# Squares of the token rows on ScalarE's own DMA queue, and chunk sums on GpSimd ahead of one TensorE column per tile

**Profiler page.** One profiled execution on the slowest core, in us unless ns is written; L12 is line 12 of the kernel. 1 busy time (PEld: TensorE's weight loads), 2 busy tenths in 40 slices (PEclk: granted clock), 3 DMA queues, 4 the chain that ended last, 5 costly groups with the idle time before them and its releaser, 6 DMA issues.

```text
span 620.9 us, 9109 instructions; the slowest of 8 cores (613.9 to 620.9 us)
## 1 busy us (share of the span) xinstructions
PE 591.8 (95%) x3436; PEld 461.4 (74%) x3436; DVE 338.5 (55%) x651; ACT 324.3 (52%) x641; POOL 164.4 (26%) x193
## 2 busy tenths in 40 slices
PE   5999899999999998999999998998989999999996
PEld 4788899999999876888888887998973333443631
DVE  3694645788698755645745645645540152654121
ACT  4565877787787736655645544746550212333100
POOL 0580000032112462740921912234341021110000
PEclk9999799999999999999999999999999999999999
DMA  8996788966666430103213024699999999999996
GB/s 216 319 288 194 230 240 262 295 203 207 206 200 207 137 106 1 69 0 94 77 32 105 35 67 138 198 307 325 306 302 321 338 316 305 332 333 315 329 336 210
DMA packets 37947, 131.94 MB, mean 212 GB/s; under 512 B 4240, under 2 KB 4496, under 8 KB 37904
## 3 DMA queue, kind: packets, MB, share of 16 engines
q1 hardware_dynamic: 37904, 131.37, 67.5%
HBM read 130.83 MB, written 0.52 MB: 212 GB/s over the span
## 4 chain that ended last, share of the span: by engine, by line
PE 71%; DMA 12%; ACT 7%; DVE 6%; issue 2%; POOL 1%; SPq 0%; DVEq 0%; ACTq 0%
PE bank L1736 16%; PE bank L2116 10%; PE bank L1740 8%; PE bank L1757 6%; PE bank L1759 6%; PE bank L1758 6%; PE bank L2101 4%; DMA raw_a<-in_wo 3%; DMA raw_c<-in_wob 3%; PE bank L2105 2%; PE bank L2013 2%; DMA raw_a<-in_ckv 2%; DMA xk_raw<-in_xk 2%; ACT high_a L748 2%; DMA raw_a<-in_qup 1%
## 5 line engine op out<-in xcount | busy, mean ns | idle before, releaser
L1161 DVE TENSOR_TENSOR low_a<-raw_a,high_a 128x1024 fp32r<-128x1024 f32 (+1 forms) x110 | 130.6, 1201 | 75.4 <-ACT high_a L748 74.6
L748 ACT ACTIVATE high_a<-raw_a 128x1024 fp32r<-128x1024 f32 (+1 forms) x116 | 114.7, 1004 | 56.0 <-DMA raw_a<-in_wo 25.0
L1736 PE MATMUL bank<-xq,high_a 128*128 128x384 f32 x320 | 95.8, 366 | 0.0
L1740 PE MATMUL bank<-xq,low_a 128*128 128x192 f32 x320 | 78.2, 255 | 0.0
L1736 PE MATMUL bank<-qn,high_a 128*128 128x384 f32 x256 | 74.2, 361 | 3.7 <-POOL low_a L661 3.7
L1740 PE MATMUL bank<-qn,low_a 128*128 128x192 f32 x256 | 62.1, 252 | 1.0 <-DVE qn L1161 1.0
L1740 PEld LDWEIGHTS bank<-xq,low_a 128*128 128x128 f32 x320 | 61.8, 194 | 0.0
L1736 PEld LDWEIGHTS bank<-xq,high_a 128*128 128x128 f32 x320 | 60.9, 191 | 0.2 <-issue 0.2
L1757 PE MATMUL bank<-high_a,c_hi 128*128 128x512 f32 x128 | 50.7, 396 | 1.1 <-DVE kr_l L1161 1.1
L1736 PEld LDWEIGHTS bank<-qn,high_a 128*128 128x128 f32 x256 | 47.4, 188 | 4.1 <-issue 4.1
L1759 PE MATMUL bank<-high_a,c_lo 128*128 128x512 f32 x128 | 49.9, 390 | 0.0
(11 more groups left out here) (295 smaller groups left out, 1219.4 us busy)
## 6 DMA issues: line engine op xcount, KB each, us to landing
raw_a<-in_gate SPq DMA_DIRECT2D x32, 512.0 KB, 4.8
raw_a<-in_wo SPq DMA_DIRECT2D x32, 512.0 KB, 6.2
raw_c<-in_bin SPq DMA_DIRECT2D x31, 512.0 KB, 8.7
raw_b<-in_bin SPq DMA_DIRECT2D x30, 512.0 KB, 9.5
raw_c<-in_wob SPq DMA_DIRECT2D x22, 512.0 KB, 15.3
raw_a<-in_qup SPq DMA_DIRECT2D x12, 512.0 KB, 5.0
raw_b<-in_kvw SPq DMA_DIRECT2D x10, 512.0 KB, 8.2
raw_b<-in_wob SPq DMA_DIRECT2D x10, 512.0 KB, 17.8
```

Of the source, the lines that this page charges most:

```text
L748: return nc.scalar.activation(dst, src, ACT.Copy)
L1161: return nc.vector.tensor_tensor(dst, src, high.bitcast(F32), ALU.subtract)
L1736: return nc.tensor.matmul(dst[:, 0:2 * WIN].rearrange("p (a w) -> p a w", a=2), w_hi[:, cols], both, start=first, stop=last)
L1740: return nc.tensor.matmul(dst[:, 0:WIN], w_lo[:, cols], highs, start=False, stop=False)
```

**Old kernel.**

- time, median of 3 runs: 622.46 us
- profiled execution: its time, its span (slowest core): 622.72 us, 620.9 us
- spans of the cores: 613.9 to 620.9 us
- TensorE busy, of the span: 591.8 us, 95%
- VectorE busy: 338.5 us, 55%
- ScalarE busy: 324.3 us, 52%
- GpSimd busy: 164.4 us, 26%
- chain that ended last, by engine: TensorE 71%, DMA 12%, ScalarE 7%, VectorE 6%

**Task.**

```python
def rms_norm(x, g):
    xf = x.astype(jnp.float32)
    y = xf * lax.rsqrt(jnp.mean(xf * xf, axis=-1, keepdims=True) + EPS)
    return (y * g.astype(jnp.float32)).astype(x.dtype)

def mla_mixer(h, cos, sin, w_in, g_qa, w_q_up, g_kva, w_kv_up, g_qn, g_kn, w_o):
    proj = h @ w_in                      # h = rms_norm(x, a_norm)
    c_q, c_kv, k_rope, gate = jnp.split(proj, [512, 1024, 1088], axis=-1)
    q = (rms_norm(c_q, g_qa) @ w_q_up).reshape(B, S, 16, 192)
    kv = (rms_norm(c_kv, g_kva) @ w_kv_up).reshape(B, S, 16, 256)
    ...                                  # q and k: norm per head, rotary part; causal attention
    return (o * jax.nn.silu(gate)) @ w_o
```

**Patch.** The sync engine's queue no longer loads the token rows. ScalarE issues them, two at a time, right behind the pair of squares that freed the two buffers; the squares are placed anew (two after row 14 of the latents, two after the latents are copied out, then two after gate chunks 0, 2 and 4 and two after 5). Rounding of the unit cq 3 moves between latent copies 1 and 2. GpSimd adds the four chunks' squares into the first, for keys and for queries; TensorE then sums one chunk per tile of 128 tokens in place of four. The input mean moves on VectorE to behind the latents' mean.

```diff
@@ -89,10 +89,9 @@
 CKV_W = LORA + ROPE
 SQ_RING = 2
 SQUARES = [("xw", i) for i in range(4)] + [("xs", i) for i in range(2 * TT)]
-SQUARES_AFTER = {13: 2, 17: 2, 21: 2, 26: 1, 27: 1, 31: 1, 32: 1, 35: 1, 37: 1}
-SQUARED_AT_KEY = {15: 2}
-SQUARED_AT_CQ = {1: 6}
-SQUARED_AT_GATE = {0: 8, 2: 10, 4: 12}
+SQUARED_AT_KEY = {14: 2}
+SQUARED_AT_CQ = {}
+SQUARED_AT_GATE = {0: 6, 2: 8, 4: 10, 5: 12}
 XK_AFTER = {0: 0, 1: 1, 2: 2, 4: 3, 5: 4, 6: 5, 8: 6, 10: 7, 12: 8}
 EARLY_AFTER = (12, 15, 18, 21, 24, 27)
 ONCE_AFTER = (14, 20, 26)
@@ -528,18 +527,6 @@
                 name, i = plan.plain[unit_of(v)]
                 sp.dma_start(plain(unit_of(v)), io[name][i]).then_inc(ld_b[v % RING], 16)
 
-            squares = [0]
-
-            def load_squares():
-
-                q = squares[0]
-                squares[0] += 1
-                name, i = SQUARES[q]
-                if q >= SQ_RING:
-                    sp.wait_ge(s_xsq, q - SQ_RING + 1)
-                sp.dma_start(sq_raw[q % SQ_RING][:, :], io[name][i]
-                             ).then_inc(ld_b[XK_UNITS + XQ_UNITS + q % SQ_RING], 16)
-
             for r, (name, i) in enumerate(plan.src):
                 before = plan.before[r]
                 if before is not None:
@@ -561,8 +548,6 @@
                 for n in XQ_AFTER.get(r, ()):
                     sp.dma_start(xq_raw[:, XQ_CH * n:XQ_CH * n + XQ_CH, :], io["xq"][n]
                                  ).then_inc(ld_b[XK_UNITS + n], 16)
-                for _ in range(SQUARES_AFTER.get(r, 0)):
-                    load_squares()
                 if (name, i) == ("kup", 2):
                     load_plain(3)
                 if (name, i) == ("vup", 2 * GROUPS_A - 1):
@@ -634,7 +619,18 @@
             within_pi(0.0, sines)
             whole_turns(0.25)
             within_pi(0.25, cosines)
+            def added(squares, signal):
+
+                for c in range(1, KL):
+                    pool.wait_ge(signal, c + 1)
+                    ins = nc.gpsimd.tensor_tensor(squares[:, 0, :], squares[:, 0, :], squares[:, c, :], ALU.add)
+                    if c < KL - 1:
+                        link(ins)
+                ins.then_inc(signal, 1)
+
+            added(sq_c, s_sqc)
             factors(F_X, P, 2)
+            added(cq_sq, s_cqsq)
 
             def square_low(i):
 
@@ -769,17 +765,28 @@
 
             squared = [0]
 
+            def load_squares(first):
+
+                if first:
+                    act.wait_ge(s_xsq, first)
+                for q in range(first, first + SQ_RING):
+                    name, i = SQUARES[q]
+                    nc.scalar.dma_start(sq_raw[q % SQ_RING][:, :], io[name][i]
+                                        ).then_inc(ld_b[XK_UNITS + XQ_UNITS + q % SQ_RING], 16)
+
             def input_squares(end):
 
                 while squared[0] < end:
-                    q = squared[0]
-                    squared[0] += 1
-                    act.wait_ge(ld_b[XK_UNITS + XQ_UNITS + q % SQ_RING], 16 * (q // SQ_RING + 1))
-                    name, i = SQUARES[q]
-                    sums = ss_w if name == "xw" else ss_k
-                    v = sq_raw[q % SQ_RING][:, :]
-                    nc.scalar.activation(v, v, ACT.Square,
-                                         accum_out=sums[:, i // 2, i % 2:i % 2 + 1]).then_inc(s_xsq, 1)
+                    for q in range(squared[0], squared[0] + SQ_RING):
+                        act.wait_ge(ld_b[XK_UNITS + XQ_UNITS + q % SQ_RING], 16 * (q // SQ_RING + 1))
+                        name, i = SQUARES[q]
+                        sums = ss_w if name == "xw" else ss_k
+                        v = sq_raw[q % SQ_RING][:, :]
+                        nc.scalar.activation(v, v, ACT.Square,
+                                             accum_out=sums[:, i // 2, i % 2:i % 2 + 1]).then_inc(s_xsq, 1)
+                    squared[0] += SQ_RING
+                    if squared[0] < len(SQUARES):
+                        load_squares(squared[0])
 
             def out_ready(n):
                 act.wait_ge(s_used, out_count(n))
@@ -818,12 +825,11 @@
                     copy(heads[:, :], cst[:, C_HEAD:C_END])
                     copy(mask_a[:, :, :], masks_f[:, 0:2 * S].rearrange("p (t s) -> p t s", t=2))
                     copy(mask_b[:, :], masks_f[:, 2 * S:2 * S + WIN])
+                    load_squares(0)
                 if k in XQ_SPLIT:
                     query_input_high(XQ_SPLIT[k])
                 input_squares(SQUARED_AT_KEY.get(k, 0))
             splits(unit("cq", 3))
-            input_squares(4)
-            splits(unit("cq", KL))
 
             def latents_high(j):
 
@@ -841,9 +847,13 @@
                 act.wait_ge(s_krd, KRU)
                 square(kr_sq[0:ROPE, :], kr_t2[0:ROPE, :]).then_inc(s_krsq, 1)
 
-            for j in range(KL):
-                latents_high(j)
+            latents_high(0)
+            latents_high(1)
+            splits(unit("cq", KL))
+            latents_high(2)
+            latents_high(3)
             rotary_halves()
+            input_squares(4)
 
             def table_sines():
                 for n, v in enumerate((sines, cosines)):
@@ -1231,7 +1241,7 @@
 
             def query_mean():
 
-                dve.wait_ge(s_sum, KL + 1)
+                dve.wait_ge(s_sum, 2)
                 nc.vector.scalar_tensor_tensor(out=q_eps[:, :], in0=bank[3][:, 0:2], scalar=1.0 / LORA,
                                                in1=mean_q[:, :], op0=ALU.mult, op1=ALU.add).then_inc(s_qmean, 1)
                 dve.wait_ge(s_qmean, 1)
@@ -1254,7 +1264,7 @@
                      gains[:, G_KVA + j:G_KVA + j + 1]).then_inc(s_cl, 1)
 
             def latent_mean():
-                dve.wait_ge(s_sum, KL)
+                dve.wait_ge(s_sum, 1)
                 nc.vector.tensor_scalar(lat_mean[:, :], sums_bank[:, 0:TT], 1.0 / LORA, None,
                                         ALU.mult).then_inc(s_lat, 1)
 
@@ -1271,7 +1281,6 @@
                 rest(cq[:, j, WIN:2 * WIN], cq_raw[:, j, :], cq[:, j, 0:WIN],
                      gains[:, G_QA + j:G_QA + j + 1]).then_inc(s_cql, 1)
 
-            input_mean()
             for j in range(KL):
                 latents_low(j)
             rotary_joined()
@@ -1342,6 +1351,7 @@
                     latent_queries_low(j - 1)
                 if j == 1:
                     latent_mean()
+                    input_mean()
 
             for j in range(KD):
                 splits(end_gate(j))
@@ -1758,12 +1768,11 @@
                 nc.tensor.matmul(dst, a_hi, b_lo, start=False, stop=False)
                 return nc.tensor.matmul(dst, a_lo, b_hi, start=False, stop=last)
 
-            def token_sums(dst, squares):
-
-                for t in range(2):
-                    for c, v in enumerate(squares):
-                        mm = nc.tensor.matmul(dst[:, t:t + 1], v[:, t * OWN:t * OWN + P], ones[:, 0:1],
-                                              start=c == 0, stop=c == len(squares) - 1)
+            def token_sums(dst, squares, step, tiles):
+
+                for t in range(tiles):
+                    mm = nc.tensor.matmul(dst[:, t:t + 1], squares[:, t * step:t * step + P], ones[:, 0:1],
+                                          start=True, stop=True)
                 mm.then_inc(s_sum, 1)
 
             def spread(dst):
@@ -1788,14 +1797,6 @@
 
             def halves(v):
                 return lambda k: (v[:, k, :].rearrange("p (a w) -> p a w", a=2), v[:, k, 0:WIN])
-
-            def latent_sums(c):
-
-                pe.wait_ge(s_sqc, c + 1)
-                for t in range(TT):
-                    mm = nc.tensor.matmul(sums_bank[:, t:t + 1], sq_c[:, c, t * P:(t + 1) * P], ones[:, 0:1],
-                                          start=c == t == 0, stop=c == KL - 1 and t == TT - 1)
-                mm.then_inc(s_sum, 1)
 
             def first_row():
 
@@ -1837,9 +1838,9 @@
             pe.wait_ge(s_cst, 16)
             for j in range(KL):
                 window_chunk(N_CQ + j, rows_of("cq", j), inputs)
-                if j < 2:
-                    latent_sums(2 * j)
-                    latent_sums(2 * j + 1)
+                if j == 1:
+                    pe.wait_ge(s_sqc, KL + 1)
+                    token_sums(sums_bank, sq_c[:, 0, :], P, TT)
                 if j == 2:
                     pe.wait_ge(s_lat, 1)
                     pe.wait_ge(s_cl, KL)
@@ -1895,9 +1896,9 @@
             for j in range(KD):
                 window_chunk(gates_at[j], rows_of("gate", j), inputs)
                 if j == 0:
-                    pe.wait_ge(s_cqsq, KL)
+                    pe.wait_ge(s_cqsq, KL + 1)
                     pe.wait_ge(s_tab, TAB_PARTS)
-                    token_sums(bank[3], [cq_sq[:, c, :] for c in range(KL)])
+                    token_sums(bank[3], cq_sq[:, 0, :], OWN, 2)
                     spread(bank[2])
                 if j == 3:
                     pe.wait_ge(s_cql, KL)
```

**Effect.** Run time went up by 0.91%.

The kernel after the change takes 629.17 us, the median of 5 runs (626.32 to 630.06), against 623.1 us before (619.77 to 624.58, 5 runs): ratio 1.0091, 95% interval 1.0051 to 1.0132. It is slower by 0.9%, where 616.2 us was forecast. The profiled execution took 626.32 us, its slowest core 624.5 us. It is the fastest of its five, 3.6 us above the profiled one of the kernel before (622.72 us), where the medians lie 6.1 us apart, so the trace shows somewhat more than half of the loss.

The account below looks back on a forecast made before the run. TensorE was taken to bound the kernel from 60 to 200 us. Removing 9.7 us, less 3.5 us for ScalarE's lateness and a short clock drop, gains about 6.2 us: 616.2 us, between 612.0 and 620.5 us.

Parts of the forecast that it names:

- the sum's condition that nothing new waits: From the query latents on: TensorE meets no new waits, the condition for removing 9.7 us.
- a shift that goes through to the end: After the query latents: TensorE's progress releases the rest of the kernel, so it shifts as a whole; about 6.2 us gained.
- ScalarE's new order: Before cq 4 is rounded: copies, squares and issues delay it; with a smaller wait for cq 5, about 2 us taken back.
- A second step: End of the first query-latent chunk: TensorE's 2.4 us gap is removed, and most likely 3.4 us of low clock behind it.
- the way to slower: Gate stage: ScalarE's issues delay unit roundings, six microsecond gaps with clock falls, end near 627 us; slower by over 1%: 0.04.
- The gap that was to go: TensorE's 2.36 us standstill at 65.5 us, after the first query-latent chunk, removed by moving the sums behind the second chunk.
- The one-column sums: Sums of squares on TensorE: three quarters of the one-column products go, about 2.6 us for latents and 1.3 us for queries.
- GpSimd's adds: Before TensorE's sums of squares: GpSimd's adding of the chunks' squares should be done in time; no cost counted.
- The queue: Weight loads, whose queue had waited 13.2 us, no longer queue behind token rows; this only makes the earlier start possible.
- A rival: Gate stage, from the experiments: loads and issues on ScalarE's own queue cost the same wherever they stand; 627 to 630 us, no chance given.
- the 9.7 us of the sum: Query-latent stage and query sums: 2.4 us gap, 3.4 us low clock, 2.6 and 1.3 us of one-column products removed.

Follow-up runs that it names:

- both moves: Against the kernel after the change: second pair of squares behind the first chunk's copy, third after query-latent chunk 2, rest after gate chunks 0, 2, 4; 622.83 us, ratio 0.9992.

**Why the prediction was wrong.**

**The outcome and the step that failed.** The forecast was 616.2 us, between 612.0 and 620.5, a gain of 6.2 us; the kernel took 629.17 us against 623.1, a loss of 6.1. The step that failed is the sum's condition that nothing new waits behind the query latents, with a shift that goes through to the end: what ScalarE's new order costs in the gate stage was put at nothing. It cost 7.2 us between the first rotary product of the keys and the sums of their squares (medians of the cores). A second step failed beside it: 2.4 us of gap and 3.4 us of low clock were counted as removed, and the gap came back one chunk later at 2.45 us with the low clock behind it.

**What bounds the stage.** The prediction said that TensorE bounds the stretch from 60 to 200 us, since it stood still there only once. That holds nearly for the kernel before, and it is what misled: the product that waits after the change, a rotary product of the queries, waited for ScalarE's result (q_g) before as well, 0.2 us on the slowest core and 1.3 us on another. ScalarE was just in time there, with nothing to spare. With its order of work changed, TensorE waited 2.45 us for VectorE's join behind it and 6.20 us for ScalarE on the slowest core.

**The main cause of the loss.** The last pair of token rows is squared one gate chunk after it is issued, in the place where ScalarE also has two weight units and the rotary part of a query to prepare. On the slowest core the load needed 10.3 us to land, ScalarE waited 0.62 and 1.89 us for it and squared for 2.1 us, and so TensorE waited 6.20 us for q_g and then ran at a granted clock of 0.50 until about 138 us. From the first rotary product of the keys to the sums of their squares TensorE took 32.6 us before and 40.0 us after. Moving this one pair one chunk later brought the whole kernel back to the time of the kernel before, ratio 0.9998 (0.998 to 1.0017), where the change as it was had 1.0091 and, measured again, 1.0102. The landing is about half of the cause. Leaving out the last pair's load, with the squares in place, took back half (1.0049); and on the three cores where ScalarE did not wait for the landing at all, TensorE still waited 3.15 to 3.61 us for q_g, where the other five had 4.2 to 6.2 us. What is left falls to the two squares at that place and to the clock behind the wait, in shares that no run tells apart. The prediction had costed ScalarE's new order up to the query latents and stopped there; of the gate stage it only said, as the way to slower, that issues might open six gaps of a microsecond and the kernel end near 627 us. That is close to the time that came, but not for that reason: it was one gap of 3 to 7 us by core and trace, and the issues by themselves did not make it, since the kernel with the pair one chunk later has the same issues at the same places. The range ended at 620.5 us, below even the kernel before, which left no room for a stage that had not been costed.

**The gap that was to go.** It was foreseen that ScalarE would round the first unit of the third chunk (cq 4; chunk 2 when counted from 0) late: its low part was put at 72.5 us, where TensorE would want it at 71. It was ready at 73.49 us, and wanted at 71.4. Overlooked was that a fall of the clock came with the wait in full (0.50 from 74 to 80 us), and that what ended last was not this unit but VectorE's join of the first chunk, at 73.76 us, whose second half ScalarE copies behind the same two squares. TensorE starts the third chunk at 73.81 us. Besides, the 5.8 us for gap and clock were read from one core: over the eight cores of the same execution the gap of the kernel before was 0.4 to 2.8 us, and on one of them the clock did not fall at all.

**The one-column sums.** This term was right. 2.6 and 1.3 us were forecast. The latents' sums take 0.95 us where two groups had some 1.8 us each at full clock (estimated from 3.38 us at 0.52, and 1.84 us), the queries' 0.51 us for 1.84, which is 2.6 and 1.3 us less. That TensorE stood 3.8 us earlier than before at the first rotary product, in the middle of the cores, fits this, as far as the gap and low clock that moved cost what they had cost. GpSimd's adds did not hold the sums up, as forecast: the last of the latents' adds ended at 68.7 us, and the sums began at 70.42.

**The queue.** The prediction said that loads no longer behind token rows would only make the earlier start possible. So they did: the third weight unit of the query latents, for whose landing ScalarE had waited until 62.5 us, was rounded at 56.8 us. A rival that laid the whole loss on ScalarE's queue as such does not hold, since the kernel with the last pair one chunk later is level with the one before with all twelve loads on that queue. What the queue costs beside that is open: no run has the one-column sums with the token rows back on the sync engine's queue, and the level kernels have the 3.9 us of the sums in them. The Trainium skill, "DMA: Bandwidth & Descriptors", section "Issuing engines are not separate DMA queues", says that transfers started by any engine run on the same 16 DMA engines and interleave, and that another issuing engine saves only the time to start them. The trace agrees so far that the two queues shared one load of the DMA engines (share 0.92 to 0.97 from 118 to 127 us) when the last pair took its 10.3 us.

**From there to the end.** That a shift goes through whole was right: 3.4 us at the rotary keys' sums and 3.35 us at the last output product, and in a second pair of traces 6.6 and 7.4 us.

**Where the gain went.** With the last pair one chunk later the kernel has lost the gap of 6 us, keeps the shorter sums, and still only equals the kernel before. With the pairs from the third on one stage earlier it is at 0.9984 (0.9965 to 1.0003). With the second pair moved as well, behind the first chunk's copy, both gaps are gone, and the kernel still is at 0.9992 (0.9969 to 1.0015). TensorE reached the tables 2.9 us earlier than without this second move, and the first rotary product no earlier: it waited 2.1 us for ScalarE's copies of the tables, and behind that the clock fell again on seven of eight cores, to 0.89 in the mean of 80 to 95 us. Landings have a part in it too: with the pairs one stage earlier TensorE waited 1.4 to 1.6 us for a unit's low part at 111 us on three cores, which it did nowhere in the first trace of the kernel before, and ScalarE had waited there 1.2 to 2.8 us for token rows just before. So an earlier start of TensorE runs into ScalarE, through its own work and through the loads that it waits for. That speaks against the 9.7 us of the sum coming whole, but is not shown for every placing of the squares, and which piece of work would have to go for it was not tried.

**What to carry to other kernels.**

An engine whose waits do not show, because another one is just behind, is not free: before moving work onto or within it, write out its order around every place where the other engine takes its results, up to the end of the stage, and not only around the gap that is to be closed. A load that is issued by the engine that uses it needs more work of that engine between issue and use than the load takes to land at the busiest point of the DMA engines; here one chunk was too short on five of eight cores, and two were enough. Even where it has landed, the work that uses it takes its place in the order. A wait costs more than its length where the clock falls behind it.

**What was not expected of the hardware.**

How long a wait was did not tell whether the clock would fall behind it. In the kernel after the change it was 0.50 from 74 to 80 us behind 2.45 us and until about 138 us behind 6.20 us, both on core 3, but it stayed at 1.00 behind 3.15 us on core 4. Behind 1.39 us (for q_g, with the last pair one chunk later) and 1.5 us (for a unit's low part, with both moves) it kept 1.00. But in a second trace of the kernel before it was 0.50 from 68 to 74 us on core 1 behind a wait of 0.66 us, at the one-column sums of the latents, while it stayed at 1.00 on core 3 behind 1.0 us at the same place. So a forecast does well to carry a gap of this size both with and without a stretch of low clock. Whether the one-column products beside the wait have a part in it was not tested.

The issue of a pair of loads on ScalarE's queue took 0.82 us in most cases, but 1.25 us on core 3 and 1.93 us on core 1 for the last pair. And one chip granted 0.95 to 0.97 over the whole span, on which the kernel before took 637.06 us, where it took 619.73 to 623.22 us in the other sets of runs: times of different chips are not to be set against each other, ratios are.
